# A hybrid decoder block on eight cores: moving softmax-denominator, gate-merge and feed-forward work between engines, and reordering the feed-forward phases

### What does this kernel compute?

```python
h = rmsnorm(x, attn_norm_g)
c_q, c_kv, k_pe, dq, dk, dv, ga, gb = split(h @ w_in)
o_a = mla_attention(c_q, c_kv, k_pe, ...) @ w_o_mla       # 8 heads, causal softmax over 4096 keys
o_b = dilated_attention(dq, dk, dv) @ w_o_dil
x = x + (sigmoid(ga + b) * o_a + sigmoid(gb + b) * o_b) @ w_out
h2 = rmsnorm(x, ffn_norm_g)
u = causal_dwconv(h2 @ w_up, conv_w, conv_b)              # width 3, 2 x 5504 features
up, gate = u[..., :5504], u[..., 5504:]
x = x + (silu(gate) * up) @ w_down
return rmsnorm(x, final_norm_g)
```

### What does the change do?

In latent attention odd key blocks are added on Pool into a second accumulator accp, and the sum over the partitions takes two fp32 products. In the gate merge the sum into sqm moves to Pool. In the feed-forward part the first tap moves from VectorE to ScalarE (Identity with scale and bias), the product into hid moves to Pool, and two chunks of the second half are computed into a small tile hidb ahead of the first w_down.

```diff
                     if kb == 0:
                         P.op("dve", ... E.tensor_copy(out=o, in_=i), reads=[Pt], writes=[acc])
+                    elif kb == 1:
+                        P.op("pool", ... E.tensor_copy(out=o, in_=i), reads=[Pt], writes=[accp])
+                    elif kb % 2 == 0:
+                        tt(acc, ..., Pt.t[:, 0:nn], acc.t[:, qlo - q0:n], ALU.add, [Pt, acc])
                     else:
-                        tt(acc, ..., Pt.t[:, 0:nn], acc.t[:, qlo - q0:n], ALU.add, [Pt, acc])
+                        tt(accp, ..., Pt.t[:, 0:nn], accp.t[:, qlo - q0:n], ALU.add, [Pt, accp], eng="pool")
...
-                            mm(Zb, Zb.t[:, 0:n], ones32.t[:], acc.t[:, 0:n], True, True, [ones32, acc])
+                            mm(Zb, Zb.t[:, 0:n], ones32.t[:], acc.t[:, 0:n], True, False, [ones32, acc])
+                            mm(Zb, Zb.t[:, 0:n], ones32.t[:], accp.t[:, 0:n], False, True, [ones32, accp])
...
+        hidb = sb(ph, "hidb4", [128, 2, 512], BF16)
...
-                            tt(sqm, sqm.t[:, m, c:c + n], tms..., tm2..., ALU.add, [tms, tm2])
+                            tt(sqm, sqm.t[:, m, c:c + n], tms..., tm2..., ALU.add, [tms, tm2], eng="pool")
...
+            def ffn_chunk(ci, dst_T, dst_slot):
+                accs = []
+                for which, mo_i in ((0, ci), (1, 43 + ci)):
+                    w = wload(w_up_d[mo_i], 16)
...
-                        ts(ac, ac.t[:], u0.t[:, 2:514], vcol(cw + 2 * 86 + mo_i), vcol(V_CONVB + mo_i), ALU.mult, ALU.add,
-                           [u0, vecs])
+                    act(ac, ac.t[:], u0.t[:, 2:514], AF.Identity, [u0, vecs], bias=vcol(V_CONVB + mo_i),
+                        scale=vcol(cw + 2 * 86 + mo_i))
...
                 sl_ = tmr.next()
                 act(sl_, sl_.t[:, 0:512], accs[1].t[:], AF.Silu, [accs[1]])
-                    tt(hid, hid.t[:, ci - c_lo, :], sl_.t[:, 0:512], accs[0].t[:], ALU.mult, [sl_, accs[0]])
+                tt(dst_T, dst_T.t[:, dst_slot, :], sl_.t[:, 0:512], accs[0].t[:], ALU.mult, [sl_, accs[0]], eng="pool")
...
+            for ci in range(0, 22):
+                ffn_chunk(ci, hid, ci)
+            for ci in range(22, 24):
+                ffn_chunk(ci, hidb, ci - 22)
+            w_down(0, 22, w_dn0_d, lambda kc: (hid, hid.t[:, kc, :]))
+            for ci in range(24, 43):
+                ffn_chunk(ci, hid, ci - 24)
+            if it < 3:
+                load_h_mo(it + 1)
+            w_down(1, 21, w_dn1_d, lambda kc: (hidb, hidb.t[:, kc, :]) if kc < 2 else (hid, hid.t[:, kc - 2, :]))
```

More of the change, by code:

```diff
@@ L382, in build_program @@
         accr = Ring([sb(ph, "acc%d" % i, [128, 512], F32) for i in range(3)])
+        accpr = Ring([sb(ph, "accp%d" % i, [128, 512], F32) for i in range(3)])
         pb = Ring(banks[0:3])
@@ L419, in build_program @@
                 Ob, Zb = ob.next()
-                acc = accr.next()
+                acc, accp = accr.next(), accpr.next()
                 for kb in range(kb_last + 1):
@@ L437, in build_program @@
                         P.op("dve", lambda E, o=acc.t[:, 0:n], i=Pt.t[:, 0:nn]: E.tensor_copy(out=o, in_=i), reads=[Pt], writes=[acc])
+                    elif kb == 1:
+                        P.op("pool", lambda E, o=accp.t[:, 0:n], i=Pt.t[:, 0:nn]: E.tensor_copy(out=o, in_=i), reads=[Pt], writes=[accp])
+                    elif kb % 2 == 0:
+                        tt(acc, acc.t[:, qlo - q0:n], Pt.t[:, 0:nn], acc.t[:, qlo - q0:n], ALU.add, [Pt, acc])
                     else:
-                        tt(acc, acc.t[:, qlo - q0:n], Pt.t[:, 0:nn], acc.t[:, qlo - q0:n], ALU.add, [Pt, acc])
+                        tt(accp, accp.t[:, qlo - q0:n], Pt.t[:, 0:nn], accp.t[:, qlo - q0:n], ALU.add, [Pt, accp], eng="pool")
                     def stage_b(Ob=Ob, Zb=Zb, Vh=Vh, Pt=Pt, k0=k0, qlo=qlo, q0=q0, n=n, nn=nn, kb=kb, kb_last=kb_last, h=h,
-                                acc=acc):
+                                acc=acc, accp=accp):
                         mm(Ob, Ob.t[:, qlo - q0:n], Vh.t[:, k0:k0 + 128], Pt.t[:, 0:nn], kb == 0, kb == kb_last, [Vh, Pt])
                         if kb == kb_last:
-                            mm(Zb, Zb.t[:, 0:n], ones32.t[:], acc.t[:, 0:n], True, True, [ones32, acc])
+                            mm(Zb, Zb.t[:, 0:n], ones32.t[:], acc.t[:, 0:n], True, False, [ones32, acc])
+                            mm(Zb, Zb.t[:, 0:n], ones32.t[:], accp.t[:, 0:n], False, True, [ones32, accp])
                         if kb == kb_last:
@@ L707, in build_program @@
                             tt(tm2, tm2.t[:, c:c + n], b.t[:, 0:n], sg.t[:, c:c + n], ALU.mult, [b, sg])
-                            tt(sqm, sqm.t[:, m, c:c + n], tms.t[:, c:c + n], tm2.t[:, c:c + n], ALU.add, [tms, tm2])
+                            tt(sqm, sqm.t[:, m, c:c + n], tms.t[:, c:c + n], tm2.t[:, c:c + n], ALU.add, [tms, tm2], eng="pool")
             lagq = []
@@ L720, in build_program @@
             lagq = []
[L721 to L737, removed]
-                        ts(ac, ac.t[:], u0.t[:, 2:514], vcol(cw + 2 * 86 + mo_i), vcol(V_CONVB + mo_i), ALU.mult, ALU.add,
-                           [u0, vecs])
[L740 to L744, removed]
-                    tt(hid, hid.t[:, ci - c_lo, :], sl_.t[:, 0:512], accs[0].t[:], ALU.mult, [sl_, accs[0]])
-                if hf == 1 and it < 3:
-                    load_h_mo(it + 1)
@@ new lines, in ffn_chunk @@
+            def ffn_chunk(ci, dst_T, dst_slot):
+                accs = []
+                for which, mo_i in ((0, ci), (1, 43 + ci)):
+                    w = wload(w_up_d[mo_i], 16)
+                    u0 = u0r.next()
+                    if it > 0:
+                        P.op("dve", lambda E, o=u0.t[:, 0:2], i=carry.t[:, mo_i, :]: E.tensor_copy(out=o, in_=i),
+                             reads=[carry], writes=[u0])
+                    for (b, c, n) in linear(w, 16, hs, lambda kc, c, n: hs.t[:, kc, c:c + n]):
+                        tt(u0, u0.t[:, c:c + n], b.t[:, 0:n], rs.t[:, c:c + n], ALU.mult, [b, rs])
+                    if it < 3:
+                        P.op("dve", lambda E, o=carry.t[:, mo_i, :], i=u0.t[:, 512:514]: E.tensor_copy(out=o, in_=i),
+                             reads=[u0], writes=[carry])
+                    ac = acr.next()
+                    cw = V_CONVW
+                    act(ac, ac.t[:], u0.t[:, 2:514], AF.Identity, [u0, vecs], bias=vcol(V_CONVB + mo_i),
+                        scale=vcol(cw + 2 * 86 + mo_i))
+                    stt(ac, ac.t[:], u0.t[:, 1:513], vcol(cw + 1 * 86 + mo_i), ac.t[:], ALU.mult, ALU.add, [u0, ac, vecs])
+                    stt(ac, ac.t[:], u0.t[:, 0:512], vcol(cw + 0 * 86 + mo_i), ac.t[:], ALU.mult, ALU.add, [u0, ac, vecs])
+                    accs.append(ac)
+                sl_ = tmr.next()
+                act(sl_, sl_.t[:, 0:512], accs[1].t[:], AF.Silu, [accs[1]])
+                tt(dst_T, dst_T.t[:, dst_slot, :], sl_.t[:, 0:512], accs[0].t[:], ALU.mult, [sl_, accs[0]], eng="pool")
@@ L748, in build_program, with w_down @@
+            def w_down(hf, nch, wdn, src_of_kc):
                 for m in range(16):
@@ L754, in build_program @@
                     for kc in range(nch):
-                        mm(b, b.t[:, :], wd.t[:, kc, :], hid.t[:, kc, :], kc == 0, kc == nch - 1, [wd, hid])
+                        src_T, src_ap = src_of_kc(kc)
+                        mm(b, b.t[:, :], wd.t[:, kc, :], src_ap, kc == 0, kc == nch - 1, [wd, src_T])
                     tt(xs, xs.t[:, m, 2:NC], b.t[:, :], xs.t[:, m, 2:NC], ALU.add, [b, xs])
```

### Where does the old version spend its time?

One profiled execution on the slowest core, in us unless ns is written; L12 is line 12 of the kernel. 1 busy time (PEld: TensorE's weight loads), 2 busy tenths in 40 slices (PEclk: granted clock), 3 DMA queues, 4 the chain that ended last, 5 costly groups with the idle time before them and its releaser, 6 DMA issues.

```text
span 6240.7 us, 78430 instructions; the slowest of 8 cores (6182.6 to 6240.7 us)
## 1 busy us (share of the span) xinstructions
PE 5117.7 (82%) x25524; PEld 2251.5 (36%) x25524; DVE 2769.7 (44%) x5082; ACT 1424.6 (23%) x2696; POOL 447.9 (7%) x843
## 2 busy tenths in 40 slices
PE   2356898899887787878669999997989979899896
PEld 1244222222223434343334444343434434344342
DVE  2454666656660212121322746237452465424563
ACT  1122545544541313131312000120001200111001
POOL 0000000000000000000011111110101101121010
PEclk7688878866878787879689999999999999999998
DMA  4333000000005323222078777996979959799694
GB/s 103 105 106 76 4 3 4 5 3 4 4 12 138 71 71 72 71 61 83 3 153 136 133 130 137 187 158 105 158 130 192 155 100 164 128 193 154 103 162 94
DMA packets 241708, 604.14 MB, mean 97 GB/s; under 512 B 22944, under 2 KB 121376, under 8 KB 236960
## 3 DMA queue, kind: packets, MB, share of 16 engines
q0 software_dynamic: 124656, 422.17, 41.0%
q1 hardware_dynamic: 116656, 176.96, 9.3%
HBM read 981.33 MB, written 39.85 MB: 164 GB/s over the span
## 4 chain that ended last, share of the span: by engine, by line
PE 55%; DVE 24%; DMA 8%; issue 7%; ACT 5%; DVEq 1%; ACTq 0%; SPq 0%; POOL 0%; POOLq 0%
PE bank L241 54%; DVE ac L256 6%; DMA x<-xT 4%; DVE u L253 3%; DVE ac L264 2%; DVE acc L253 2%; DVE h L256 2%; DMA w<-w_gate 2%; ACT tm L250 1%; DMA h<-Hs 1%; DVE hid L253 1%; ACT sq L250 1%; DVE tm L256 1%; PE tbank L543 1%; DVEq L142 1%
## 5 line engine op out<-in xcount | busy, mean ns | idle before, releaser
L241 PE MATMUL bank<-h,w 128*128 128x512 bf16 (+1 forms) x12832 | 2480.4, 349 | 277.7 <-DMA h<-Hs 112.6
L241 PEld LDWEIGHTS bank<-h,w 128*128 128x128 bf16 x12832 | 1113.7, 98 | 1625.4 <-issue 363.0
L241 PE MATMUL bank<-hid,wd 128*128 128x512 bf16 x2752 | 622.5, 387 | 139.7 <-DVE hid L253 138.7
L253 DVE TENSOR_TENSOR acc<-pt,acc 128x512 f32<-128x512 bf16 (+2 forms) x920 | 547.0, 595 | 261.1 <-ACT pt L250 183.6
L256 DVE SCALAR_TENSOR_TENSOR ac<-u,vecs_sb,ac 128x512 f32<-128x512 f32 x688 | 516.8, 751 | 72.7 <-DVE ac L264 0.9
L250 ACT ACTIVATE tm<-ac 128x512 f32<-128x512 f32 x172 | 108.3, 630 | 1608.5 <-DVE ac L256 1608.4
L253 DVE TENSOR_TENSOR x<-bank,x 128x512 f32<-128x512 f32 (+1 forms) x208 | 135.3, 651 | 745.4 <-PE bank L241 722.3
L250 ACT ACTIVATE pt<-bank,vecs_sb 128x512 bf16<-128x512 f32 (+1 forms) x640 | 382.9, 602 | 347.1 <-PE bank L241 206.4
L241 PE MATMUL bank<-pt,vh 128*128 128x512 bf16 (+1 forms) x960 | 396.5, 413 | 78.2 <-DVE pt L253 50.9
L256 DVE SCALAR_TENSOR_TENSOR tm<-bank,bm 128x256 f32<-128x256 f32 (+2 forms) x224 | 85.9, 384 | 813.7 <-PE tbank L543 801.6
L241 PEld LDWEIGHTS bank<-hid,wd 128*128 128x128 bf16 x2752 | 272.4, 99 | 481.0 <-issue 170.0
(11 more groups left out here) (84 smaller groups left out, 3989.2 us busy)
## 6 DMA issues: line engine op xcount, KB each, us to landing
w<-w_up POOLq DMA_DIRECT2D x344, 512.0 KB, 6.3
h<-Hs SPq DMA_DIRECT2D x36, 2048.0 KB, 10.1
w<-w_gate POOLq DMA_DIRECT2D x128, 512.0 KB, 11.6
wd<-w_dn POOLq DMA_DIRECT2D x64, 704.0 KB, 7.8
wd<-w_dn POOLq DMA_DIRECT2D x64, 672.0 KB, 7.4
x<-xT SPq DMA_DIRECT2D x16, 2048.0 KB, 12.2
w<-w_out POOLq DMA_DIRECT2D x64, 512.0 KB, 9.5
w<-w_dil POOLq DMA_DIRECT2D x36, 512.0 KB, 21.5
```

The lines of the kernel that those rows point to most:

```text
L241: P.op("pe", lambda E: E.matmul(out_ap, lhsT=lhsT_ap, rhs=rhs_ap, start=start, stop=stop), reads=reads, writes=[out_T])
L253: P.op(eng, lambda E: E.tensor_tensor(out=out_ap, in0=in0, in1=in1, op=op), reads=reads, writes=[out_T])
```

### How long did it take before?

| | before |
|---|---|
| timed runs, median of 2 | 6388.12 us (6256.5 and 6519.75) |
| the profiled execution's own time | 6242.18 us |
| its span on the slowest core | 6240.7 us |
| PE / DVE / ACT / POOL busy | 82% / 44% / 23% / 7% |
| chain that ended last, by engine | PE 55%, DVE 24%, DMA 8%, issue 7%, ACT 5%, POOL 0% |
| conv taps `ac<-u,vecs_sb,ac` on DVE | x688, mean 751 ns |
| Silu `tm<-ac` on ACT | x172, mean 630 ns |
| fp32 products `bank<-acc,ones32_sb`, 128x512 (two records for each product) | x64, median of all forms 1061 ns |

### What did the forecast say?

Prediction: Pool's in-order list serializes load, matmuls and chain, leaving TensorE idle over half the time. Profiled 6,250 + chunks 1,720 + gate merge 640 + stage boundaries 100 + clock 300 = 9,000 us, range 8,350 to 9,750.

### What happened to the run time?

Slower: a run takes 42.8% more time than it did.

The changed kernel takes 8927.58 us, median of 11 runs, against 6360.07 us (10 runs) before. The ratio is 1.428 with a 95% interval of 1.423 to 1.434: 43% slower. The forecast was 9,000 us, with 8,350 to 9,750.

The account below looks back on a forecast made before the run.

Parts of the forecast that it names:

- the path of the loop: Up-projections: Pool's hid multiply waits for its chunk's chain before the next two loads; load, matmuls, chain serial, about 18.5 us.
- a chunk costs 18.5 us at the full clock: Up-projections: issue and landing 6.3 us, matmuls 7.0, then chain and hand-offs; 10 us more per chunk, 1,720 us over 172.
- The 8.51 us that it started from: Up-projections before the change: VectorE's time for one chunk, from one hid multiply to the next, against TensorE's 7.0 us.
- 300 us on the clock: TensorE: pauses might lower its clock, costing up to 7 us a chunk on top; 300 us put in.
- the gate merge at 10 us more a step: Gate merge: sqm sum precedes four loads; landing 6.3 to 11.6 us and 2 us tail exposed, 64 x 10 = 640 us.
- 100 us on the phase changes: Stage boundaries: they lose their prefetch too, costing about 100 us.
- Attention was to cost 60 us: Latent attention: 32 more fp32 products at about 2 us add 60 us, some given back by VectorE's relief.
- If Pool's work did not hold back the loads: Whole kernel: VectorE's relief and overlapped phase change give about 5,950 us; chance 0.03 faster by over 2%, 0.02 within 2%.
- the tap on ScalarE would lighten VectorE: Up-projections: moving first tap and hid multiply off VectorE frees about 1.2 us a tile; alone, some 250 us over 172 chunks.

### Why was the prediction right, and where it was not?

The main cause of the slowdown: in the last stage two products were moved to Pool, which also issues all weight loads, and they stand in its list in front of the next loads. Each waits for the end of its own chunk's chain, so prefetch eight tiles deep becomes none, and load, matmuls and vector chain run one after another. The chunk of the up phase goes from 8.24 to 20.5 us in the mean, the step of the gate merge from 10.1 to 20.4 us. With the loads put ahead of the products in the same list, and nothing else changed, the kernel took 6179 us instead of 8928; with the two products back on VectorE it took 6248 us; with the hid product alone moved to Pool in the old kernel, 8394 us.

The forecast named this cause and the path of the loop, load, matmuls, chain, product. Point by point:

- It said that a chunk costs 18.5 us at the full clock, 10 more than before, 1,720 us in all. Right in mechanism; measured 20.5 us with the clock as it was, 12.3 more, 2,112 us in all. From the end of the product to the first matmul were 5.3 us where 6.3 had been put, the burst of matmuls took 9.4 us instead of 7.0, and from its end to the next product were 4.6 us where the parts named come to 3.9 (the tap alone 0.82 instead of 0.6 us). The 8.51 us that it started from was one slow chunk; the mean was 8.24.
- It put 300 us on the clock, and this term rested on a misread row. It said that TensorE had waited 16.37 us and then still ran 16 matmuls at full speed, in 3.65 us. The 16.37 us were how long that load took; TensorE computed on other tiles meanwhile and had idled only 1.41 us before those matmuls. Where it had really idled, 5.08 us at 3963.53 us of the same trace, the next 16 matmuls took 6.54 us. So the trace of the kernel before spoke for the lower clock, not against it. Measured, the same 14,576 matmuls of the last stage were busy 491 us longer; a chunk's burst took 2.4 us more, and a merge step's 44 matmuls 12.0 us in the later iterations where 9.6 had been counted.
- It put the gate merge at 10 us more a step, 640 us; measured 10.3 us, 658 us. Two parts of it offset each other: the first matmul came 5.8 us after the product in the mean, where 6.3 to 11.6 us had been put, and 1.1 us of tail stood for 2, while the clock added 2.4 us. The 11.6 us was a median of the kernel before, with up to eight loads under way.
- It put 100 us on the phase changes. After the two large terms nothing is left over (about -20 us). The old waits for VectorE there vanished, 138.7 us, and waits for wd and w_out, 156 us, came.
- Attention was to cost 60 us for 32 more fp32 products, part of it given back. The sign was wrong: the stage got 43 us shorter (1294 to 1251 us), and in the two other kernels with this split whose stage was measured it took 1251 and 1249 us on the slowest core. ScalarE had idled 170.3 us for acc before a pt tile and idles 87.9 us now. The granted clock differs too, which the sum did not foresee: 0.76 in this stage before, 0.82 now. With the two products back on VectorE two cores stayed at a clock of 0.75 in this stage and were about 30 us longer in it than the six at 0.83, so a good part of the 43 us goes with the clock. The split was not run alone, so how the 43 us are made up, and what moved the clock, is not shown.
- If Pool's work did not hold back the loads, it said, the change would give 5,950 us. With the loads ahead it gave 6,179 us. The chunk was nearly right (7.4 us for a forecast of 7), but 172 us of waiting for the w_down tiles stayed, because those loads still stood behind the last product.
- That the tap on ScalarE would lighten VectorE was wrong as a saving of time. The forecast put the relief by tap and product at 1.2 us a tile; the tap's 0.54 us and half of a product's 0.69 are 0.9. And with the products on VectorE a chunk took 8.67 us, against 8.24 us with the tap on VectorE too, as VectorE idled 0.74 to 0.79 us a tile for ScalarE's result.

That the total came out within 1% of 9,000 us is luck in part. The clock was put some 190 us too low; against it chunk and merge were put some 80 us too high at the full clock, the phase changes some 120, and the other stages got 75 us shorter, which the sum did not hold.

The loads can't simply be given to another engine. They cast fp32 weights to bf16 on the way, and the Trainium skill, "DMA: Bandwidth & Descriptors", section "SWDGE vs HWDGE vs iDMA", ties a cast during DMA to the queue of GpSimd. No run here tried another queue.

### What carries over to other kernels?

Before an operation is moved to an engine, look at what else that engine's list holds: an idle engine that issues DMAs is not free, since every wait that is put into its list is a wait of all loads behind it. Put the loads of the coming steps in front of the operation, as far ahead as there are buffers, for every kind of tile (here 0, 1 and 4 chunks ahead gave 20.5, 10.5 and 7.4 us a chunk). A step that is moved off a busy engine saves nothing there if that engine's next instruction waits for it. And before a wait on the chain of waits is read as an idle engine, look at that engine's own timeline: the load may have run beside its work.

### What did the runs show of the hardware?

TensorE's clock fell in a stage where it sat idle for 44% of the time. The granted clock of the last stage was 0.97 before, 0.76 in the changed kernel and 0.96 with the loads ahead. The windows view of these stretches (stretch, length, busy us (x instructions) of PE, PEld, DVE, ACT, POOL, granted clock, DMA share, GB/s), before, changed, loads ahead:

```profile
3177.00:6240.00 3063.00, 2758.23 (x14576) 1249.20 (x14576) 1456.32 (x2671) 350.98 (x549) 417.11 (x784) 0.97 0.83 144
```

```profile
3103.00:8917.00 5814.00, 3249.61 (x14576) 1354.37 (x14576) 1131.82 (x2075) 632.81 (x893) 720.76 (x1040) 0.76 0.41 76
```

```profile
3103.00:6138.00 3035.00, 2753.41 (x14576) 1252.94 (x14576) 1219.67 (x2075) 630.41 (x893) 722.83 (x1036) 0.96 0.83 146
```

The same 14,576 matmuls are 491 us longer in the second: 3,249.61 of 5,814 us busy, against 2,758.23 of 3,063. Within a merge step the first weight loads follow each other by 0.43 us, as in these lines of the changed kernel's timeline, which is 512 columns at 1.2 GHz, after TensorE had idled 7.68 us; the second group of 16 in the same step ran in 3.63 us, at 2.4 GHz:

```profile
4629.01 0.15 PEld L241 LDWEIGHTS bank<-h,w 128*128 128x128 bf16 x1 [0.27 <-issue]
4629.44 0.15 PEld L241 LDWEIGHTS bank<-h,w 128*128 128x128 bf16 x1 [0.28 <-issue]
...
4636.63 3.63 PE L241 MATMUL bank<-h,w 128*128 128x512 bf16 x16
```

The kernel before shows both speeds as well. At the start of its second iteration 16 matmuls took 6.54 us after TensorE had idled 5.08 us, and 3.63 us after an idle time of 1.41 us:

```profile
3963.53 6.54 PE L241 MATMUL bank<-h,w 128*128 128x512 bf16 x16 [5.08 <-DVE tm L253]
...
4008.22 1.03 PE L241 MATMUL bank<-mo,w 128*128 128x512 bf16 x4
4010.65 3.63 PE L241 MATMUL bank<-h,w 128*128 128x512 bf16 x16 [1.41 <-DMA w<-w_gate]
```

VectorE slows down beside Pool when both add tiles, and Pool does not. In attention VectorE's add into acc had a median of 692 ns before and 1162 ns in the changed kernel, where Pool adds into accp (1157 ns). The second median mixes two cases. Of the 128x512 adds, the 126 that no instruction of Pool overlapped still took 692 ns in the median, and the 232 that Pool overlapped for more than half of their time took 1.52 us. Pool's own 128x512 adds took 1.16 us in the median either way. In tile view, before and changed:

```profile
L253 DVE TENSOR_TENSOR acc<-pt,acc x920: 149/692/694, 627.1 to 1856.6; 128x512 f32<-128x512 bf16 x152, 128x2 f32<-128x2 bf16 x24, 128x256 f32<-128x256 bf16 x8
```

```profile
L253 DVE TENSOR_TENSOR acc<-pt,acc x440: 150/1162/1675, 623.7 to 1804.5; 128x512 f32<-128x512 bf16 x116, 128x2 f32<-128x2 bf16 x19, 128x256 f32<-128x256 bf16 x12
```

So half of the adds moved away, and VectorE's time in them fell only from 547 to 465 us. The Trainium skill, "SBUF — State Buffer", section "Who interferes with whom", says that a VectorE instruction with two SBUF inputs contends with a GpSimd instruction that reads SBUF; the trace agrees with that for VectorE: 0.69 us alone, 1.52 us overlapped. A small copy shows it more sharply. In the kernel with the loads ahead VectorE copies two columns of u into carry. All 101 of these copies that began while Pool computed a hid product ended 0.02 to 0.03 us after that product did, with a median of 1.12 us; the 157 others took 0.17 us in the median:

```profile
4176.22 1.27 POOL L253 TENSOR_TENSOR hid<-tm,ac 128x512 bf16<-128x512 f32 x1 [4.94 <-ACT tm L250]
4176.33 1.18 DVE L757 COPY carry<-u 128x2 f32<-128x2 f32 x1
...
4180.07 0.17 DVE L757 COPY carry<-u 128x2 f32<-128x2 f32 x1
```

Pool's product of 128x512 took 1.26 us where VectorE takes 0.69. The Trainium skill, "GPSIMD Engine Reference", section "3.1 Elementwise — side-by-side cycle accounting", gives about 2.6 cycles per element at 1.2 GHz, by which an estimate is 1.1 us and its start-up, and the trace agrees.
